# Strassen's seven block products in the down-projection of the second feed-forward pass

**Profiler page.** How to read it: one execution, slowest core, us unless ns; L and a number is a source line. 1 busy time by engine, 2 the same in 40 slices (tenths; PEclk the granted TensorE clock), 3 DMA queues, 4 the chain that set the end, 5 groups by cost and what they waited for, 6 DMA issues and landing times.

```text
span 3233.1 us, 59024 instructions; the slowest of 8 cores (3216.7 to 3233.1 us)
## 1 busy us (share of the span) xinstructions
PE 3167.2 (98%) x19000; PEld 1454.6 (45%) x19000; DVE 2170.8 (67%) x3499; ACT 1435.4 (44%) x2188; POOL 679.6 (21%) x774
## 2 busy tenths in 40 slices
PE   7999999999999999999999999999999999999998
PEld 3444444444444444444455454444444444444443
DVE  4778684856648567484588888888557476485675
ACT  4556542433324234242777777763223232242331
POOL 5665702122021220220000000002121120211212
PEclk9999999999999999999999999999999999999999
DMA  8899989789898997796555555459557366474561
GB/s 154 163 173 178 184 219 255 208 195 230 202 243 210 207 239 218 219 221 177 172 170 166 172 183 170 158 178 314 167 167 220 130 178 181 168 215 133 177 205 63
DMA packets 210378, 612.87 MB, mean 190 GB/s; under 512 B 112144, under 2 KB 112400, under 8 KB 167824
## 3 DMA queue, kind: packets, MB, share of 16 engines
q1 hardware_dynamic: 202608, 541.81, 54.5%
q0 software_dynamic: 7472, 67.29, 16.4%
HBM read 558.88 MB, written 138.94 MB: 216 GB/s over the span
## 4 chain that ended last, share of the span: by engine, by line
PE 89%; DVE 3%; issue 2%; DMA 2%; ACT 1%; SPq 1%; DVEq 0%; POOL 0%; POOLq 0%; ACTq 0%
PE psb L333 37%; PE psb L499 18%; PE psb L518 12%; PE psb L341 11%; PE psb L432 2%; PE psb L477 2%; DMA ring<-wc 1%; PE psb L487 1%; PE psb L613 1%; PE psb L618 1%; PE psb L658 1%; PE psb L385 1%; PE psb L664 1%; SPq L1473 1%; DMA ring<-wsrc 1%
## 5 line engine op out<-in xcount | busy, mean ns | idle before, releaser
L333 PE MATMUL psb<-xb,ring 128*128 128x512 bf16 x6368 | 1380.8, 379 | 9.0 <-DMA ring<-wc 5.6
L333 PEld LDWEIGHTS psb<-xb,ring 128*128 128x128 bf16 x6368 | 622.3, 98 | 762.6 <-issue 13.8
L823 ACT ACTIVATE cb<-psb,zero,vec 128x512 f32<-128x512 f32 x352 | 274.1, 779 | 836.9 <-PE psb L333 834.3
L499 PE MATMUL psb<-ring,gbuf 128*128 128x512 bf16 x2640 | 572.2, 379 | 0.6 <-DVE ple L1129 0.6
L499 PEld LDWEIGHTS psb<-ring,gbuf 128*128 128x128 bf16 x2640 | 258.2, 98 | 312.3 <-issue 1.6
L939 DVE TENSOR_TENSOR R<-R,psb 128x512 f32<-128x512 f32 x128 | 83.2, 679 | 462.4 <-PE psb L499 445.4
L894 ACT ACTIVATE Pt<-psb,zero 128x1024 bf16<-128x1024 f32 (+3 forms) x312 | 330.0, 1080 | 68.7 <-PE psb L618 67.0
L815 ACT ACTIVATE ge<-cb,vec 128x512 f32<-128x512 f32 x352 | 254.3, 722 | 226.4 <-DVE cb L1067 226.3
L1324 POOL TENSOR_TENSOR rs<-mv,epst 128x1 f32<-128x1 f32 x128 | 39.6, 309 | 1486.7 <-DVE mv L947 1486.7
L1355 POOL TENSOR_TENSOR R<-R,alpha_t 128x1024 f32<-128x1024 f32 x64 | 149.5, 2355 | 767.6 <-DMA R<-res 767.5
L1064 DVE SCALAR_TENSOR_TENSOR cb<-psb,vec,cb 128x511 f32<-128x511 f32 x352 | 263.8, 749 | 48.5 <-ACT gh L827 15.6
(11 more groups left out here) (129 smaller groups left out, 3241.2 us busy)
## 6 DMA issues: line engine op xcount, KB each, us to landing
ring<-wc SPq DMA_DIRECT2D x304, 1024.0 KB, 7.2
res<-R SPq DMA_DIRECT2D x96, 512.0 KB, 9.0
R<-res SPq DMA_DIRECT2D x96, 512.0 KB, 11.9
wc<-wsrc POOLq DMA_DIRECT2D x44, 1024.0 KB, 16.4
zrow<-zn SPq DMA_DIRECT2D x96, 256.0 KB, 10.6
ring<-wc SPq DMA_DIRECT2D x32, 768.0 KB, 17.4
X<-xN SPq DMA_DIRECT2D x32, 512.0 KB, 16.5
out<-R SPq DMA_DIRECT2D x31, 512.0 KB, 3.7
```

The lines of the kernel that those rows point to most:

```text
L333: i = pe.matmul(ps[b], lhsT=w[:, kc * 512 + col:kc * 512 + col + 128], rhs=src[:, kc, :], start=kc == 0, stop=kc == 7)
L499: i = pe.matmul(ps[bs[tb]], lhsT=gbuf[:, j, tb * 128:tb * 128 + 128], rhs=slot(L)[:, j8 * 512:j8 * 512 + 512], start=j == 0, stop=j == NFF ...
L823: act.activation(out=cb[j % 3][:, :], in_=ps[b], func=AF.Identity, bias=zero[:, :], scale=vcol(dw, 2 * NFF + j)).then_inc(*c_act.up((s, t, ...
```

**Old kernel.**

| what | value |
|---|---|
| time, median of 3 | 3230.26 us (3229.96 to 3231.22) |
| the profiled execution | 3234.62 us, span of its slowest core 3233.1 us |
| spans of the eight cores | 3216.7 to 3233.1 us |
| granted TensorE clock | 0.998 to 0.999 of full on every core |
| PE busy | 3167.2 us, 98% of the span |
| DVE / ACT / POOL busy | 67% / 44% / 21% |
| share of PE in the chain that ended last | 89% |
| DMA | 612.87 MB, mean 190 GB/s |

**Computes.**

```python
D_MODEL, BATCH, SEQ, DEPTH = 1024, 8, 4096, 2
D_FF = ((8 * D_MODEL // 3) + 127) // 128 * 128          # 2816

def conv_ffn(x, w_up, dw_w, dw_b, w_down):
    gate, val = jnp.split(x @ w_up, 2, axis=-1)
    gate = causal_dwconv(gate, dw_w, dw_b)
    return (jax.nn.gelu(gate) * val) @ w_down

def reference(...):
    for i in range(DEPTH):
        mix = pool_conv_mixer(...) if i % 2 == 0 else chunked_rel_attention(...)
        x = layer_norm(DEEPNORM_ALPHA * x + mix, ln_mix_g[i], ln_mix_b[i])
        ffn = conv_ffn(x, ffn_w_up[i], ffn_dw_w[i], ffn_dw_b[i], ffn_w_down[i])
        gate = jax.nn.sigmoid(x @ ple_w_gate[i] + ple_b_gate[i])
        ple = gate * (p[i] @ ple_w_proj[i])
        x = layer_norm(DEEPNORM_ALPHA * x + ffn + ple, ln_ffn_g[i], ln_ffn_b[i])
```

**Change tried.** In D, the down-projection of a tile is written as a 2x2 block product: the left matrix has token halves (256 tokens each) by halves of the hidden dimension (11 chunks each), the right one halves of the hidden dimension by halves of the output columns. Seven products of 22 matmuls (11 chunks by 2 token blocks) replace the eight that 176 matmuls amount to. VectorE makes the five sums or differences of `gbuf` blocks that are needed as left operands (`gate_sum`, 128x2816 bf16 each) and adds or subtracts the seven results into `R` (`fast_add`, 20 operations of 128x512 in a tile, where there were 8). Product m6 is accumulated in the banks of m3, and m7 in those of m1. The seven right operands are made once, in tiles 1 to 3 of B: per chunk (11 of them) four f32 quadrants are loaded, VectorE makes five sums, ScalarE two plain bf16 copies, and all seven are stored to `wcs`. D loads ten ring blocks of them in a tile, where it loaded six; the six down-projection blocks of D are no longer converted by GpSimd's queue. The last tile of D uses the same products, with m7 done token block by token block, and finishes token blocks 2, 3, 0, 1.

```diff
@@ -29,7 +29,17 @@
 LAYER = {"B": 0, "D": 1}
 
 OUT_AT = {"B": 5, "D": 9}
-SHORT = tuple(w + DN + h * 3 + 2 for w in (W_B, W_D) for h in range(2))
+SHORT = tuple(W_B + DN + h * 3 + 2 for h in range(2))
+
+W_S, NSUM, HK = 60, 10, 11
+PRODUCTS = ("m3", "m4", "m2", "m6", "m1", "m5", "m7")
+ONTO = {"m6": "m3", "m7": "m1"}
+SUMS = {"m2": 0, "m6": 1, "m1": 2, "m5": 3, "m7": 4}
+ADDS = {"m3": ((0, 1, 1),), "m4": ((0, 0, 1), (1, 0, 1)), "m2": ((1, 0, 1), (1, 1, -1)), "m6": ((1, 1, 1),),
+        "m1": ((1, 1, 1),), "m5": ((0, 0, -1), (0, 1, 1)), "m7": ((0, 0, 1),)}
+BEFORE = {("m5", 1): ("m3", 0), ("m5", 0): ("m4", 0), ("m2", 0): ("m4", 1), ("m6", 0): ("m2", 1), ("m1", 0): ("m6", 0),
+          ("m7", 0): ("m5", 0)}
+LAST_ADD = {(0, 0): ("m7", 0), (0, 1): ("m5", 1), (1, 0): ("m2", 0), (1, 1): ("m1", 0)}
 
 
 
...
         dn_pe = C("dn_pe")
         rec_act = C("rec_act")
+        quad_land = C("quad_land")
+        combo_dve = C("combo_dve")
+        combo_act = C("combo_act")
+        combo_back = C("combo_back")
+        gsum_dve = C("gsum_dve")
+        za_dve = C("za_dve")
         block = st.enter_context(nc.Block())
 
         def release(L, key):
...
-        to_convert = (list(range(W_B, W_B + WG)) + list(range(W_K, W_D + DN)) + [W_D + WG, W_D + WG + 1, NBLK + 1] + list(range(W_D + DN, W_D + WG)))
+        def combos(t):
+            return range(4 * t - 4, min(4 * t, HK)) if 1 <= t <= 3 else range(0)
+
+
+        to_convert = (list(range(W_B, W_B + WG)) + list(range(W_K, W_D + DN)) + [W_D + WG, W_D + WG + 1, NBLK + 1])
         conv_index = {blk: i for i, blk in enumerate(to_convert)}
         EARLY = 17
 
         def converted(blk):
+            if blk >= W_S:
+                return combo_back.at(HK - 1)
             i = conv_index[blk]
             return conv_land[i % NCONV].at(i)
 
...
@@ -445,6 +470,45 @@
                     pe.matmul(ps[b], lhsT=poolw[:, g * 128:(g + 1) * 128], rhs=dbuf[:, g, :], start=True,
                               stop=True).then_inc(B.full[b], 1)
 
+
+            def seven_products(t):
+
+                LS, banks = {}, {}
+
+                def block(c):
+                    if c // 8 not in LS:
+                        LS[c // 8] = acquire(W_S + c // 8)
+                    return slot(LS[c // 8])
+
+                for m, nm in enumerate(PRODUCTS):
+                    if nm in ONTO:
+                        bs = banks[ONTO[nm]]
+                        for i in range(2):
+                            b, n = B.take_at(("D", t, nm, i), bs[i])
+                            pe.wait_ge(B.free[b], n)
+                    else:
+                        bs = [open_bank(("D", t, nm, i), R8) for i in range(2)]
+                    banks[nm] = bs
+                    if nm in SUMS:
+                        pe.wait_ge(*gsum_dve.at((t, nm)))
+                    by_rows = nm == "m7" and t == NT - 1
+                    for j, i in [(j, i) for i in range(2) for j in range(HK)] if by_rows else [(j, i) for j in range(HK) for i in range(2)]:
+                        c = m * HK + j
+                        w = block(c)
+                        if nm == "m3":
+                            g = gbuf[:, j, i * 128:i * 128 + 128]
+                        elif nm == "m4":
+                            g = gbuf[:, HK + j, 256 + i * 128:384 + i * 128]
+                        else:
+                            g = gsum[SUMS[nm]][:, j, i * 128:i * 128 + 128]
+                        mm = pe.matmul(ps[bs[i]], lhsT=g, rhs=w[:, c % 8 * 512:c % 8 * 512 + 512], start=j == 0 and nm not in ONTO,
+                                       stop=j == HK - 1, skip_group_check=True)
+                        if j == HK - 1:
+                            mm.then_inc(B.full[bs[i]], 1)
+                        elif c % 8 == 7 and i == 1:
+                            mm.then_inc(*dn_pe.up((t, "c", c // 8)))
+                            table["rel", LS[c // 8]] = ("dn", t, "c", c // 8)
+                release(LS[NSUM - 1], ("D", t, "m7", 1))
 
             def ffn(s, t):
                 w0, n = FFN_OF[s], nxb(s, t)
@@ -478,16 +542,8 @@
                                           rhs=wp[:, kc, h * 512:h * 512 + 512], start=kc == 0, stop=kc == 1)
                         i.then_inc(B.full[b], 1)
                 pe.wait_ge(*B.emptied((s, t, "v", NFF - 1)))
-                if s == "D" and t == NT - 1:
-                    Ls = [acquire(w0 + DN + i) for i in range(6)]
-                    for tb in range(4):
-                        for h in range(2):
-                            b = open_bank((s, t, "z", tb, h), R8)
-                            for j in range(NFF):
-                                i = pe.matmul(ps[b], lhsT=gbuf[:, j, tb * 128:tb * 128 + 128],
-                                              rhs=slot(Ls[h * 3 + j // 8])[:, j % 8 * 512:j % 8 * 512 + 512], start=j == 0,
-                                              stop=j == NFF - 1)
-                            i.then_inc(B.full[b], 1)
+                if s == "D":
+                    seven_products(t)
                     return
...
@@ -833,17 +889,36 @@
                         gelu(j - 1)
                     if t == 0 and j == OUT_AT[s]:
                         gelu(j)
+                    if s == "B" and j in (14, 20):
+                        plain_quadrants(t, 0 if j == 14 else 1)
                 gelu(NFF - 1)
                 for k in range(8):
                     act.wait_ge(*B.emptied((s, t, "pg", k // 2, k % 2)))
                     act.activation(out=tg[k % 2][:, :], in_=tg[k % 2][:, :], func=AF.Tanh, bias=zero[:, :],
                                    scale=0.5).then_inc(*tanh_act.up((s, t, k)))
 
+                if s == "B":
+                    plain_quadrants(t, 2)
+                if s == "B" and t == 3:
+                    act.wait_ge(*combo_back.at(HK - 1))
                 for g in bias_heads(t) if s == "B" else ():
                     act.wait_ge(*bt_land[g % NST].at(g))
                     for h in range(2):
                         act.activation(out=Bt[:, g, h * 512:h * 512 + 512], in_=bstage[g % NST][:, 128 - h * 128:640 - h * 128],
                                        func=AF.Exp, bias=zero[:, :]).then_inc(*bias_act.up((g, h)))
+                if s == "B":
+                    plain_quadrants(t, 3)
+
+            def plain_quadrants(t, k):
+                if k >= len(combos(t)):
+                    return
+                u = combos(t)[k]
+                act.wait_ge(*quad_land.at((u, 3)))
+                if u:
+                    act.wait_ge(*combo_back.at(u - 1))
+                for o, q in ((2, 0), (5, 3)):
+                    i = act.activation(out=combo[:, o, :], in_=quad[:, q, :], func=AF.Identity, bias=zero[:, :])
+                i.then_inc(*combo_act.up(u))
 
...
@@ -939,11 +1014,57 @@
                     i = dve.tensor_tensor(out=R[tb][:, cols], in0=R[tb][:, cols], in1=ps[b], op=ALU.add)
                 i.then_inc(B.free[b], 1)
 
+            def added(t, nm, i, k):
+                return B.emptied(("D", t, nm, i)) if k == len(ADDS[nm]) - 1 else za_dve.at((t, nm, i, k))
+
+            def fast_add(t, nm, i):
+
+                b, n = B.of(("D", t, nm, i))
+                dve.wait_ge(B.full[b], n + 1)
+                for k, (half, h, sign) in enumerate(ADDS[nm]):
+                    tb, cols = half * 2 + i, slice(h * 512, h * 512 + 512)
+                    if (nm, k) in BEFORE:
+                        nm0, k0 = BEFORE[nm, k]
+                        dve.wait_ge(*added(t, nm0, i, k0))
+                    else:
+                        dve.wait_ge(*ple_pool.at(("D", t, tb * 2 + h)))
+                    v = dve.tensor_tensor(out=R[tb][:, cols], in0=R[tb][:, cols], in1=ps[b], op=ALU.add if sign > 0 else ALU.subtract)
+                    v.then_inc(*((B.free[b], 1) if k == len(ADDS[nm]) - 1 else za_dve.up((t, nm, i, k))))
+
+            def gate_sum(t, nm):
+
+                a11, a12 = gbuf[:, 0:HK, 0:256], gbuf[:, HK:2 * HK, 0:256]
+                a21, a22 = gbuf[:, 0:HK, 256:512], gbuf[:, HK:2 * HK, 256:512]
+                x, y, op = {"m2": (a21, a22, ALU.add), "m6": (a21, a11, ALU.subtract), "m1": (a11, a22, ALU.add),
+                            "m5": (a11, a12, ALU.add), "m7": (a12, a22, ALU.subtract)}[nm]
+                dve.wait_ge(*B.emptied(("D", t, "v", NFF - 1)))
+                if t:
+                    dve.wait_ge(*B.filled(("D", t - 1, nm, 1)))
+                dve.tensor_tensor(out=gsum[SUMS[nm]][:, :, :], in0=x, in1=y, op=op).then_inc(*gsum_dve.up((t, nm)))
+
+            def combo_sum(t, k, e):
+                if k >= len(combos(t)):
+                    return
+                u = combos(t)[k]
+                if e == 0:
+                    dve.wait_ge(*quad_land.at((u, 3)))
+                    if u:
+                        dve.wait_ge(*combo_back.at(u - 1))
+                o, x, y, op = ((0, 1, 3, ALU.subtract), (1, 2, 0, ALU.subtract), (3, 0, 1, ALU.add), (4, 0, 3, ALU.add),
```

(153 more changed lines are left out.)

**Outcome.** The kernel now needs 0.55% more time.

The changed kernel takes 3248.4 us (3248.26 and 3248.61) against 3230.6 us before: slower by half a per cent, ratio 1.0055 with a 95% interval of 1.0039 to 1.0072. The forecast was 3207 us.

The account below looks back on a forecast made before the run. TensorE was taken to bound D: 38.2 us saved over eight tiles, less 6 on the tail and 9 for late loads and quadrant waits in B, gives 23 us less, 3207 us; range 3194 to 3224.

Parts of the forecast that it names:

- The gain of the second pass: In D: 154 matmuls in place of 176 save 22 x 217 ns = 4.8 us a tile, 38.2 us in eight.
- VectorE's new work: Beside D's down-projection: five sums and 20 additions, 23 us, with the moments 28, fit a window of 33.4 us.
- The extra 4 MB of weights a tile: In D: 4 MB more per tile at a DMA share of 0.55, with room.
- The tail: In D's last tile: work queues before m7's additions, last moments come about 7 us after the last matmul; 6 us lost.
- The cost of making the sums: In B's tiles 1 to 3: 7.9 MB added to each at a DMA share of 0.92; 9 us lost in all.
- The late ring loads and the waits for quadrants: In B's tiles 1 to 3: late weight blocks and waits in VectorE's and ScalarE's order, 3 us a tile, 9 in all.
- The strongest way to the other side: B's DMA queues saturate, three tiles each stretch 11 us or more, D's products wait for loads: 3240 us; slower given 0.06.

**Why the prediction was wrong.**

**The main cause.** The loss is made where the weight sums are made, in tiles 1 to 3 of the first feed-forward pass: they took 450.4 us instead of 399.3. With the second pass's change alone, and no sums made, the kernel took 3198.2 us, 0.9898 of the time before; with the sums it took 3248.4. So the change gains 32 us in one pass and loses 50 in the other. The three tiles are 56.7 us longer than three undisturbed ones of 131.23 us: 41.3 us of it are TensorE's waits for VectorE, which itself stood for a load, 7.3 are waits for weight blocks, and about 8 are the lower clock after each wait (TensorE busy for 401.8 us with the matmuls that took 394.1 before).

**The gain of the second pass: right.** It was put at 4.8 us a tile from the 22 matmuls that fall away at 217 ns. A tile went from 131.23 to 126.48 us. VectorE's new work was put at 28 us in a window of 33.4; a gate sum took 1.90 us in the mean where 1.8 was put (the rate that it was put by, 692 ns for 1,024 elements, gives 1.90 as well, so 1.8 was a slip), and TensorE never waited in that pass. The extra 4 MB of weights a tile cost nothing at a DMA share of 0.58.

**The tail: right.** The last tile's gain was to be eaten by additions, centerings and scales in front of m7's; the last moments were to come 7 us after the last matmul and came 7.5 us after it (3237.3 against 3229.8), and the end was 1.2 us later than before relative to the down-projection's start. That is the 6 us on the tail: 4.8 not gained and 1.2 lost.

**The cost of making the sums: the step that failed.** The late ring loads and the waits for quadrants were put at 3 us a tile, 9 in all; they cost 50. The prediction had the right rows in hand, a DMA share of 0.92 at 212 GB/s and 7.9 MB more a tile, and treated them as two small frictions. Two things were wrong in the term.

First, the order of the engines. The weight sums of a tile are made in up to four pieces, one for each chunk. The second piece is loaded into the single quadrant buffer after the first piece's sums are made, at the end of step 17 of the up-projection, and is wanted at step 20; a step is about 3.5 us. From the first issue of that load to VectorE standing at it were 9.6, 5.7 and 5.7 us in the three tiles, and to its landing 24 to 25. A smaller transfer did not make that either: with loads and stores cut to an eighth of their bytes the kernel took 3227.2 us, VectorE stood 38.6 us in all and TensorE 24.9; SyncE took 11 to 14 us to issue the four small quadrants as well. With the quadrants loaded for the first piece only it took 3225.2 us, and VectorE now stood for the store out of the single sum buffer, with TensorE waiting as long (24.8 us). I had compared the transfer's time with the slack of the banks and not with the distance between its issue and its use.

Second, room on the queues. From the shares, the DMA engines were busy for 0.89 x 399 = 355 us in these tiles before and 0.86 x 450 = 387 after: had the tiles kept their clean 393.7 us, the share would have been 0.98, an estimate. When the pieces were moved to later places, the waits for VectorE all but vanished and waits for weight blocks came up, 30 us; 3230.5 us in all. The same transfers sent to device memory without waiting for the sums (3244.1 us) cost 46 us over the kernel with the second pass's change alone, though nothing held them back as the sums do. And when GpSimd's conversions of other weights were taken out of the three tiles as well, these ran at 131.2 us each, with nine of the eleven pieces made in them and no wait beside the last two.

The two causes do not add up; my reading, which no run shows by itself, is that while TensorE stands for one the other catches up. Moving only the pieces gave back 18 of the 50 us. Moving only the conversions to tiles 4 to 7 gave back 22 us in tiles 1 to 3 and cost 21 in the next four: 3246.9 us in all. Moving both gave back all of the loss in tiles 1 to 3 and 32 us in the whole kernel (3216.8 us, 0.995 of the time before), with tiles 4 to 7 26 us longer than in the change.

**The strongest way to the other side** had been named, saturated queues that stretch each tile by 11 us or more, with 3240 us. It came so in size and half so in mechanism: 17 us a tile, most of it seen as waits for VectorE, and D's products did not wait. The 11 us a tile had no working behind them, so that 3248 came near 3240 is in part luck. It was left a chance of 6%, which a stretch at a share of 0.92 did not justify. The Trainium skill, "DMA: Bandwidth & Descriptors", Issuing engines are not separate DMA queues, says that transfers issued by different engines end up on the same 16 DMA engines and interleave. The run with GpSimd's conversions moved away agrees: in tiles 1 to 3, with the pieces at their later places, SyncE's ring loads then landed after 12.7 us at the median, and with the conversions there after 14.4 or 15.4, by where the stretch is cut.

What stays open: how the 50 us divide between order and bytes, and how much of the order's part is SyncE's slow issue behind its transpose and row loads, which no run took away. The runs give 29 us for the order with few bytes and 46 for the bytes with no order, and the sum of the two is more than the whole; whether places and conversions can be chosen so that all seven tiles run clean was not tried.

**What to carry to other kernels.**

A transfer into a single buffer whose reuse is part of an in-order engine's program has a fixed distance from issue to use: lay it beside the time from issue to landing in that very stretch, the queue's own issue time included, and not beside the median of the kernel, and remember that the engine stands with all that is behind it. In a stretch with a DMA share of 0.9, as here, added megabytes are best paid with others that leave, and moving those to the next stretch helps only as far as that one has room. Work done once to save matmuls later is costed where it is done, by the engine that bounds there; here the saving was exact to a microsecond and the once-only work cost more than all of it.

**What the runs showed of the hardware.**

Issuing the four loads of 256 KB into SBUF on SyncE's queue took 1.8 to 15.2 us, and all that SyncE has to issue next waits for it. The DMA share alone did not tell which: in the changed kernel it took 3.4 us in a stretch at 0.99, and 14.4 us at 1.01. The four that are issued behind a transpose, ring loads and row loads took 10.4 to 15.0 us in every such run, also with GpSimd's conversions moved away (10.4 to 12.7) and with 32 KB in place of 256 (11.0 to 13.9). A wait of 15 us cost TensorE about 3 us more, since the matmuls behind it began at the lower level of the clock (eight in 3.62 us, then eight in 2.36, then eight in 1.89). A bf16 sum of 2,816 elements a partition, all operands in SBUF, took 1.62 us at the median and 1.90 in the mean (up to 2.7), against 0.68 us for 512 elements with an f32 operand in PSUM: 0.57 against 1.33 ns an element.
